# Gathers of a tile ordered by halves of its tokens, x1 laid out copy by copy, and the spread parts reordered

## What was changed

Parts: in the expert choice, the query of head h + 1 now comes ahead of the halves of head h (query columns are double buffered in `attnT`), the softmax comes ahead of the last pick, its exponential and the dealing of experts become parts of their own (`exp`, `deal`), and the tail's last five parts have groups of their own. In the first block TensorE may run ahead in the next block's parts from group 31 on instead of 36. Mixer statistics are formed after every second `out` part, and `norm` writes tile 0 of x1 directly, so one copy of x1 is left instead of two. Gathers: in every tile but the first, the slots of quadrants 0 and 1 come in groups 0 to 31 and those of quadrants 2 and 3 in groups 32 to 63. `turn_over` then lays one piece of x1 per group: the second half's copies in groups 8 to 15 and the next tile's first half in groups 48 to 55.

```diff
--- before.py
+++ after.py
@@ -62,25 +62,34 @@
     + [p for m in range(0, KD, 2)
        for p in ([("gate", m), ("gate", m + 1)] if m else []) + [("branch", m), ("branch", m + 1)]]
     + [("out", n) for n in range(4)] + [("norm", 0), ("norm", 1), ("x1turn", 0), ("x1turn", 1)]
-    + [p for h in range(PH) for p in [("query", h), ("halves", h)] + ([("pick", 0, h // 2)] if h % 2 else [])]
-    + [("softmax", 0), ("gates", 0), ("publish",)]
+
+    + [p for h in range(PH) for p in ([("query", h)] if h < 2 else []) + ([("query", 2)] if h == 2 else [])
+       + ([("query", h + 1)] if 2 <= h < PH - 1 else []) + [("halves", h)] + ([("softmax", 0)] if h == PH - 1 else [])
+       + ([("pick", 0, h // 2)] if h % 2 else [])]
+    + [("exp", 0), ("deal", 0), ("gates", 0)]
 )
 
-TAIL = tuple([p for h in range(PH) for p in [("rank", h)] + ([("pick", 1, h // 2)] if h % 2 else [])] + [("softmax", 1), ("gates", 1)])
-
-
-FIRST = PARTS[:PARTS.index(("query", 0))] + [("begin",)] + [
-    p for h in range(PH) for p in [("query", h), ("halves", h)]
-    + ([("gates0", h // 2 - 1)] if h % 2 == 0 and h > 2 else [])
-    + ([("pick", 0, h // 2), ("softmax0", h // 2)] + ([("gates0", 0)] if h == 1 else []) if h % 2 else [])
-] + [("gates0", 3)]
+TAIL = tuple([p for h in range(PH) for p in [("rank", h)] + ([("softmax", 1)] if h == PH - 1 else [])
+              + ([("pick", 1, h // 2)] if h % 2 else [])] + [("exp", 1), ("deal", 1), ("gates", 1)])
+
+
+FIRST = PARTS[:PARTS.index(("query", 0))] + [("begin",)]
+for _p in PARTS[PARTS.index(("query", 0)):PARTS.index(("softmax", 0))]:
+    FIRST += [("softmax0", _p[2]), _p] if _p[0] == "pick" else [_p]
+    if _p[0] == "query" and _p[1] in (2, 3):
+        FIRST += [("exp0" if _p[1] == 2 else "gates0", 0)]
+    elif _p[0] == "query" and _p[1] in (5, 7):
+        FIRST += [("exp0", (_p[1] - 3) // 2)]
+    elif _p[0] == "halves" and _p[1] in (4, 6):
+        FIRST += [("gates0", _p[1] // 2 - 1)]
+FIRST += [("softmax0", 3), ("pick", 0, 3), ("exp0", 3), ("gates0", 3)]
 LEAD = FIRST[:FIRST.index(("gates0", 0)) + 1]
 FOLLOW = FIRST[len(LEAD):]
 FOLLOW_END = 30
 
 HEAD = 5
-TAIL_AT = [HEAD + 3 * n for n in range(len(TAIL))]
-FIRST_TAIL_AT = [FOLLOW_END + 1 + 2 * n for n in range(len(TAIL))]
+TAIL_AT = [HEAD + 3 * n for n in range(len(TAIL) - 5)] + [HEAD + n for n in (31, 33, 34, 36, 39)]
+FIRST_TAIL_AT = [FOLLOW_END + 1 + 2 * n for n in range(len(TAIL) - 5)] + [FOLLOW_END + n for n in (22, 23, 24, 25, 27)]
 MIX_START = 9
 FIRST_MIX_START = FOLLOW_END + 6
 AHEAD = 3
@@ -88,10 +97,10 @@
 
 _EFFORT = dict.fromkeys(("kv", "qa", "qr", "kr", "vr", "gr", "gate", "out", "query"), 5) | dict.fromkeys(
     ("branch", "ret_out", "norm"), 3) | dict.fromkeys(("scores", "halves", "pick"), 2) | {
-    ("probs", 1, 1): 4, ("turn", 1, 1): 7, ("x1turn", 0): 5}
+    ("probs", 1, 1): 4, ("turn", 1, 1): 7, ("x1turn", 0): 5, ("exp", 0): 4, ("exp0", 3): 4, ("deal", 0): 3, ("gates", 0): 3}
 EFFORT = np.cumsum([_EFFORT.get(p, _EFFORT.get(p[0], 1)) for p in PARTS]).tolist()
 
-FOLLOW_EFFORT = np.cumsum([_EFFORT.get(p[0], 1) for p in FOLLOW]).tolist()
+FOLLOW_EFFORT = np.cumsum([_EFFORT.get(p, _EFFORT.get(p[0], 1)) for p in FOLLOW]).tolist()
 
 PAIRS = [p for p in PARTS if p[0] in ("kv", "qa", "qr", "kr", "vr", "gr", "gate", "out", "query")
          or (p[0] == "branch" and p[1] % 2 == 0)]
@@ -101,7 +110,7 @@
 
 USES = []
 for _p in PARTS:
-    _n = {"scores": 2, "turn": 2, "ret_scores": 2, "ret_out": 2, "x1turn": 2, "norm": 0, "rank": 0, "pick": 0, "softmax": 0, "gates": 0, "probs": 0, "publish": 0}
+    _n = {"scores": 2, "turn": 2, "ret_scores": 2, "ret_out": 2, "x1turn": 2, "norm": 0, "rank": 0, "pick": 0, "softmax": 0, "gates": 0, "probs": 0, "exp": 0, "deal": 0}
     USES += [(*_p, i) for i in range(_n.get(_p[0], 1))]
 USE_AT = {u: n for n, u in enumerate(USES)}
 
@@ -194,7 +203,7 @@
             vr[:, :, :].rearrange("p t n -> p (t n)"), swish.rearrange("p t n -> p (t n)"))]
         onehot = sb("onehot", [P, 2 * QUARTER, TOPK])
         cand = onehot[:, 0:QUARTER, :].rearrange("p s a -> p (s a)").rearrange("p (h c) -> p h c", h=2)
-        queryT = attnT[:, 0:2, :]
+        queryT = attnT[:, :, :].rearrange("p (w a) n -> p w a n", w=2)
         small = sb("small", [P, 32])
         stats = sb("stats", [P, RH, 6])
         mv = sb("mv", [P, RH, 2])
@@ -285,6 +294,14 @@
 
             return at(b, 16 * PLACE.count(PLACE[g]), 16 * PLACE[:g + 1].count(PLACE[g]))
 
+        def slot(b, g):
+
+
+            n = g % TGROUPS
+            if not started(b) and g < TGROUPS:
+                return n * PAIR
+            return n % (TGROUPS // 2) * NQ + n // (TGROUPS // 2) * PAIR
+
         def quadrant(n):
 
             return slice(n * Q, (n + 1) * Q)
@@ -357,7 +374,7 @@
         def _(pool):
             def gathers(b):
                 for g in range(GROUPS):
-                    t, s0 = g // TGROUPS, (g % TGROUPS) * PAIR
+                    t, s0 = g // TGROUPS, slot(b, g)
                     if not started(b) and t == 0:
                         if g % (TGROUPS // 4) == 0:
                             pool.wait_ge(experts_published, g // (TGROUPS // 4) + 1)
@@ -390,7 +407,7 @@
                     if kind == "qa":
                         i = pos[0]
                         if i == 0 and started(b):
-                            act.wait_ge(published, at(b, TILES, 0))
+                            act.wait_ge(published, at(b, 1, 0))
                         copy(qT[:, 2 * i:2 * i + 2, :].rearrange("p j n -> p (j n)"), (*part, 0), b, HD ** -0.5)
                     elif kind in ("qr", "kr"):
                         i = pos[0]
@@ -457,12 +474,12 @@
                             act.wait_ge(experts_published, at(b, TILES, 3))
                         act.activation(kept_scores[h // 4][:, h % 4].rearrange("p a n -> p (a n)"), bank[:, 2 * NK:], ACT.Copy).then_inc(scores_kept, 1)
                     elif kind == "query":
-                        copy(queryT[:, :, :].rearrange("p a n -> p (a n)"), (*part, 0), b)
-                    elif kind == "softmax0":
+                        copy(queryT[:, pos[0] % 2].rearrange("p a n -> p (a n)"), (*part, 0), b)
+                    elif kind == "exp0":
                         q = pos[0]
                         act.wait_ge(first_diff, q + 1)
                         act.activation(topv[:, 2 * q:2 * q + 2, :], topv[:, 2 * q:2 * q + 2, :], ACT.Exp).then_inc(first_exp, 1)
-                    elif kind == "softmax":
+                    elif kind == "exp":
                         t = pos[0]
                         act.wait_ge(gdiff_ready, at(b, TILES, t))
                         act.activation(topv[:, :, :], topv[:, :, :], ACT.Exp).then_inc(gexp_done, 1)
@@ -678,7 +695,7 @@
                             bank = bank_of(*part, i)
                             for k in range(4):
                                 last = pe.transpose(bank[:, k * P:k * P + P],
-                                                    x1n[:, t, (4 * i + k) * P:(4 * i + k + 1) * P], ident)
+                                                    (x1n if t else x1)[:, t, (4 * i + k) * P:(4 * i + k + 1) * P], ident)
                             last.then_inc(bank_full, 1)
                     elif kind == "halves":
                         h = pos[0]
@@ -689,14 +706,14 @@
                         for t in range(TILES):
                             for half in range(2):
                                 last = pe.matmul(bank[:, (t * 2 + half) * P:(t * 2 + half + 1) * P],
-                                                 queryT[:, half, t * P:t * P + P], keys[:, half, :],
+                                                 queryT[:, h % 2, half, t * P:t * P + P], keys[:, half, :],
                                                  start=True, stop=True)
                         last.then_inc(bank_full, 1)
                     yield
 
             def up(b, g):
 
-                t, s0 = g // TGROUPS, (g % TGROUPS) * PAIR
+                t, s0 = g // TGROUPS, slot(b, g)
                 if g % TGROUPS == 0 and started(b):
                     pe.wait_ge(acc_read, at(b, TILES, t - 1))
                 pe.wait_ge(diag_ready, at(b, GROUPS, g + 1))
@@ -722,7 +739,7 @@
                     if own and g <= FOLLOW_END:
                         follow(g, own, own_done)
                     if mix:
-                        spread(g, mix, done, ahead=g >= FIRST_MIX_START or not own, begin=FIRST_MIX_START if own else MIX_START)
+                        spread(g, mix, done, ahead=g > FOLLOW_END or not own, begin=FIRST_MIX_START if own else MIX_START)
                     up(b, g - 1)
 
             own, own_done = mixer(0, FIRST), [0]
@@ -910,17 +927,17 @@
                         dve.scalar_tensor_tensor(out=to, in0=to, scalar=ALPHA,
                                                        in1=bank.rearrange("p (t n) -> p t n", t=TILES),
```

(90 more changed lines are left out.)

## The computation

```python
q = (xt @ w_query).reshape(T, PEER_HEADS, 2, PEER_HALF_DIM)          # 8 heads, 2 halves of 128
half_scores = jnp.einsum("thpd,pnd->thpn", q, sub_keys)
half_vals, half_idx = lax.top_k(half_scores, PEER_TOPK)                # 16 of 128
cand_scores = half_vals[:, :, 0, :, None] + half_vals[:, :, 1, None, :]
top_scores, top_pos = lax.top_k(cand_scores.reshape(T, PEER_HEADS, 256), PEER_TOPK)
experts = jnp.take_along_axis(cand_idx, top_pos, axis=-1)
gates = jax.nn.softmax(top_scores, axis=-1)
...
down = jnp.take(expert_down, eb, axis=0)
up = jnp.take(expert_up, eb, axis=0)
act = jax.nn.gelu(jnp.einsum("phkd,pd->phk", down, xb), approximate=False)
out = jnp.einsum("phk,phkd->pd", gb * act, up)
...
x = layer_norm(DEEPNORM_ALPHA * x + y, ln_ffn_gain[l], ln_ffn_bias[l])
```

## Where the time went without the edit

| what | value |
|---|---|
| median of 3 runs | 3254.27 us (3253.91 to 3256.82) |
| profiled execution | 3256.52 us, span 3253.0 us |
| PE (TensorE matmul) busy | 2307.3 us, 71% |
| DVE (VectorE) busy | 2187.4 us, 67% |
| ACT (ScalarE) busy | 814.1 us, 25% |
| POOL (GpSimd) busy | 1143.0 us, 35% |
| gathers (software queue) | 1073.81 MB, 80.1% of 16 DMA engines' span |
| weights and the rest (q1) | 158.44 MB, 12.2% |
| chain that ended last | DMA 32%, PE 29%, DVE 21%, issue 11% |

### One profiled run, no edit

The page is one execution under the profiler, slowest core; times in us unless marked ns, Lnnn a source line. Parts: engine busy times, 40 slices in busy tenths (PEclk is TensorE's granted clock), DMA queues, the critical chain, the costliest instruction groups (busy, mean ns, idle before and its releaser), DMA issues.

```text
span 3253.0 us, 35761 instructions
## 1 busy us (share of the span) xinstructions
PE 2307.3 (71%) x10624; PEld 1252.9 (39%) x10624; DVE 2187.4 (67%) x5296; ACT 814.1 (25%) x2961; POOL 1143.0 (35%) x1028
## 2 busy tenths in 40 slices
PE   8894566879877568788767568788877554456554
PEld 7793233546545225354434134454534110001000
DVE  1317688885478878766478878866477988765444
ACT  1101232332222223322122223422222222222222
POOL 0002342333342433433333434433333444445442
PEclk9997787989888789899988788888988777777777
DMA  4244998999999999999999999999999999999997
GB/s 181 88 159 189 373 421 344 391 385 413 407 421 382 407 418 421 393 418 421 421 421 405 402 413 407 405 414 421 421 421 419 375 421 421 419 407 420 421 422 322
DMA packets 170553, 1238.80 MB, mean 381 GB/s; under 512 B 18928, under 2 KB 19056, under 8 KB 20208
## 3 DMA queue, kind: packets, MB, share of 16 engines
q0 software_dynamic: 147456, 1073.81, 80.1%
q1 hardware_dynamic: 21744, 158.44, 12.2%
q10 hardware_dynamic: 1152, 4.19, 0.3%
HBM read 1232.17 MB, written 4.19 MB: 380 GB/s over the span
## 4 chain that ended last, share of the span: by engine, by line
DMA 32%; PE 29%; DVE 21%; issue 11%; ACT 4%; POOL 2%; DVEq 0%; POOLq 0%; ACTq 0%; SPq 0%
DMA rows<-rows_dram,expert 31%; PE ps L706 10%; PE ps L565 10%; DVE rows L1117 6%; PE ps L560 3%; PE ps L670 2%; POOL rows L371 2%; PE ps L657 1%; DVE rest L758 1%; DVE laid L1062 1%; ACT diag L487 1%; DVE expert L1054 1%; DVE onehot L964 1%; DVE onehot L969 1%; DVE part_e L971 1%
## 5 line engine op out<-in xcount | busy, mean ns | idle before, releaser
L371 POOL DMA_INDIRECT rows<-rows_dram,expert x1024 | 1142.8, 1116 | 2077.3 <-PE ps L706 1503.5
L1117 DVE CUSTOM_DVE_ANT_0 rows<-rows,laid 128x1024 f32<-128x1024 f32 x1024 | 1223.9, 1224 | 666.7 <-DMA rows<-rows_dram,expert 635.4
L706 PE MATMUL ps<-rows,diag 128*32 128x512 f32 x4096 | 1095.3, 746 | 745.0 <-ACT diag L487 744.5
L706 PEld LDWEIGHTS ps<-rows,diag 128*32 128x32 f32 x4096 | 207.2, 126 | 1489.9 <-ACT diag L487 1040.2
L565 PE MATMUL ps<-xT,weights 128*128 128x256 f32 x2880 | 668.0, 392 | 45.7 <-DVE ret L877 29.2
L565 PEld LDWEIGHTS ps<-xT,weights 128*128 128x128 f32 x2880 | 558.3, 196 | 204.3 <-issue 92.5
L477 ACT ACTIVATE hact<-hdot 128x2 f32<-128x2 f32 x512 | 103.9, 203 | 1887.5 <-DVE hdot L1117 1887.0
L487 ACT ACTIVATE diag<-const,hact 128x32 f32<-128x32 f32 x1024 | 272.7, 313 | 97.0 <-PE ps L706 80.9
L480 ACT ACTIVATE hact<-hact,gate 128x1 f32<-128x1 f32 x1024 | 245.6, 287 | 16.8
L560 PEld LDWEIGHTS ps<-weights,xT 128*128 128x128 f32 x1152 | 133.9, 196 | 13.1 <-issue 12.9
L560 PE MATMUL ps<-weights,xT 128*128 128x128 f32 x1152 | 136.6, 280 | 0.0
(11 more groups left out here) (145 smaller groups left out, 1426.2 us busy)
## 6 DMA issues: line engine op xcount, KB each, us to landing
weights<-weights_dram SPq DMA_DIRECT2D x140, 1024.0 KB, 9.1
rows<-rows_dram,expert POOLq DMA_INDIRECT x1024, 15.6
xT<-xT_dram SPq DMA_DIRECT2D x4, 1024.0 KB, 7.8
x1n<-xn_dram SPq DMA_DIRECT2D x4, 1024.0 KB, 13.5
out_dram<-x ACTq DMA_DIRECT2D x8, 512.0 KB, 8.6
par<-par_dram SPq DMA_DIRECT2D x1, 2308.0 KB, 14.9
const<-const_dram SPq DMA_DIRECT2D x1, 730.0 KB, 8.1
keys<-keys_dram SPq DMA_DIRECT2D x1, 128.0 KB, 14.7
```

The source lines that it names most:

```text
L371: pool.indirect_dma_start(out=rows[:, buf].rearrange("p a d -> p (a d)"), out_offset=None, in_=rows_d, in_offset=bass.IndirectOffsetOnAxis ...
L706: last = pe.matmul(acc[quadrant((s0 + i) % NQ), t, n * 512:n * 512 + 512], diag[:, g % 2, i, :], rows[:, buffer(g, i), 1, n * 512:n * 512 ...
L1117: ins = dve.tensor_tensor_reduce(rows[:, buf, 0, :], rows[:, buf, 0, :], laid[:, first + i, :], 1.0, 0.0, ALU.mult, ALU.add, hdot[:, g % D ...
```

## On the chip

New time over old: 0.9979, so close to no change.

The changed kernel takes 3247.63 us (median of 17 runs, 3244.73 to 3252.37) against 3254.79 us before (17 runs beside them). The ratio is 0.9979, with a 95% interval of 0.9971 to 0.9986: about 7 us faster. The forecast was 3227 us and 27 us faster. The time lies inside the stated range, but the gain is a quarter of the forecast one.

The account below looks back on a forecast made before the run. From about 300 us the kernel is bound by moving expert rows at 421 GB/s, with 86 us run dry. Terms 11 + 4 + 14 + 2 = 31 us, taken as 27, give 3227 us, range 3198 to 3250.

Parts of the forecast that it names:

- the first tile: Start of the gather stage: 11 us from starting TensorE's projections singly, 4 us from the new query and halves order.
- the last turn: Last turn between tiles: 2 us gained by dealing out copies of x1 one a group.
- the lead-in: Before 300 us: 2 us gained, as one copy of x1 and statistics of 2.5 us drop out.
- the three block ends: At the ends of blocks: 4 us gained each, from x1 copies laid one a group and split deals.
- one TensorE burst at 525 us: Dip at 500 to 550 us, 15 us: starting three projections one at a time from group 31 gives 11 us back.
- the new order of query and halves: Rest of the first tile: with a second query buffer it shortens TensorE's waits, 4 us gained.
- the price of the bunches: At 2550 us: 375 of 421 GB/s, 5.5 us, read as the cost of laying x1 in two bunches.
- its way to be slower: Groups 112 to 120: added copies and query work delay releases 5 us more per block end, 3268 us; chance of slower 0.08.

## Looking back

### Why the prediction was right about the first tile and wrong about the block ends

The prediction took the expert transfers as the bound (421 GB/s when they stream), counted 86 us in which they stood still after 300 us, and gave each part of the change a share of it. That frame held: the shortfall of all stages together fell by 8 us by these rounded figures and the profiled span by 7.5 us. By term: the first tile was to give 15 us and gave 15, the last turn 2 and gave 3, the lead-in 2 and gave 5; after 3200 us 2 us were lost that no term had. What failed was the term of the three block ends: 12 us of gain were forecast, and from 800 to 2625 us, in the steady blocks with these ends, 13 us were lost. The Trainium skill, in DMA: Bandwidth & Descriptors, section Specifications, gives 435 GB/s as the fabric's ceiling; the 421 of these windows lie just under it. The same page, in the section Where 436 GB/s comes from, gives about 358 GB/s as HBM's limit for one NeuronCore, half of a stack's 716, and says that this side binds transfers between HBM and SBUF; these gathers from HBM ran at 421 with one core of the chip at work, so for this case the measurement decides.

**The first tile, right in its sum and its burst, and half luck in the rest.** The prediction gave 11 us to breaking up one TensorE burst at 525 us, and 4 us to the new order of query and halves: 15 us. The stretch from 300 to 800 us went from 389 to 402 GB/s, which is 15 us less shortfall. Cut finer, in GB/s:

| stretch | before | changed | only the run-ahead changed | all new parts, old order of gathers |
|---|---|---|---|---|
| 300 to 450 us | 396 | 419 | 400 | 417 |
| 450 to 600 us | 379 | 407 | 409 | 403 |
| 600 to 800 us | 391 | 386 | 390 | 384 |

The burst lies in the second stretch, whose shortfall fell by 10 us. (The three stretches add up to 16 us, the whole to 15, by rounding.) With only TensorE's run-ahead changed, one condition in the kernel before, it fell by 11 us there, and the kernel took 3246.88 us, a ratio of 0.9981: the matmuls that free ring buffers then come between the three projections and not after them. The other 8 us were won from 300 to 450 us, where the run-ahead does nearly nothing and the new parts do it with the old order of gathers as well. There the kernel before shows the wait that the prediction meant, VectorE idle for 8.94 us until the scores of a query part were there:

```profile
379.54 8.15 PE L565 MATMUL ps<-xT,weights 128*128 128x256 f32 x32
...
387.73 0.60 ACT L385 ACTIVATE attnT<-ps 128x512 f32<-128x512 f32 x1 [7.48 <-PE ps L565]
...
391.20 0.30 DVE L754 MAX8 val<-ps 128x8 f32<-128x128 f32 x1 [8.94 <-ACT merged L458]
```

In the changed kernel VectorE has no such wait from 375 to 450 us. Whether that is all of the 8 us was not tried alone. From 600 to 800 us the new parts lost 2 us again, so the 4 us forecast for the rest of the tile came out as 6 by one gain twice as large and one loss that had no term of its own.

**The last turn, right.** 2 us were foreseen; the last block's stretch went from 419 to 421 GB/s, 3 us.

**The lead-in, wrong in cause.** 2 us were foreseen from one copy and some statistics less; the first gather did not start sooner (GpSimd's wait for the first experts ended after 293.5 us before and 293.9 us changed). What moved was 1.95 MB of weights, fetched from 250 to 300 us, ahead of the first gathers: 4.6 us of transfer at 421 GB/s. That this term has the right sign is luck.

**The three block ends, wrong.** A block end is where the next block's experts must be ready and x1 is laid for the next tile. The prediction gave the three of them 4 us of gain each. It read the 375 GB/s from 2550 to 2600 us as the price of laying x1 in two bunches of 5.5 us, which the change deals out one copy a group. The trace of before speaks against that, and a finer look would have shown it:

```profile
2570.00:2580.00 10.00, 7.32 (x20) 1.47 (x22) 9.75 (x24) 3.15 (x14) 2.93 (x2) 0.51 0.70 268
2580.00:2590.00 10.00, 6.63 (x30) 1.25 (x26) 8.50 (x15) 3.25 (x14) 7.20 (x6) 1.00 0.88 338
...
2585.00:2590.00 5.00, 2.01 (x10) 0.38 (x8) 4.88 (x9) 1.22 (x5) 4.08 (x4) 1.00 1.00 413
...
2590.00:2600.00 10.00, 3.63 (x8) 0.56 (x8) 9.79 (x15) 1.21 (x5) 3.23 (x4) 0.67 1.01 426
2600.00:2610.00 10.00, 6.86 (x24) 1.45 (x24) 8.65 (x15) 3.65 (x15) 8.47 (x6) 0.65 1.01 421
```

The transfers fall short from 2570 to 2585 us. The bunches are laid from 2585.6 to 2599.2 us, by the timeline:

```profile
2584.35 1.23 DVE L1117 CUSTOM_DVE_ANT_0 rows<-rows,laid 128x1024 f32<-128x1024 f32 x1 [1.38 <-DMA rows<-rows_dram,expert]
...
2585.62 5.56 DVE L1062 COPY laid<-x 32x1024 f32<-32x1024 f32 x8
...
2593.62 5.58 DVE L1062 COPY laid<-x 32x1024 f32<-32x1024 f32 x8
```

While they run, the rate is 413 and 426 GB/s, and it stays at 421 behind them; just ahead of them VectorE waited 1.38 us for a transfer. It had caught up, and the bunches used slack. The loss came earlier, in the crowd before them: the top-16 searches, picks and deals of the next block's experts, about 8 us each, between groups whose two dot products take 2.3 us. From 2570 to 2580 us VectorE was busy 9.75 of 10 us and no dot product waited for a transfer, so work added there delays the release of buffers. With all new parts and the copies placed well (below) the steady blocks' shortfall was 43 us, as in the kernel before: neither the spread copies nor the split deals gave any of the 12 us.

**The main cause of the outcome.** The change moved eight copies from that slack into that crowd, groups 112 to 119 of a block's 128. There the distance from one group to the next went from 2.3 to 3.1 us where nothing else stood between. From the group behind the third pick to the group behind the gates of the third block, nine groups, VectorE took 54.4 us (2510.45 to 2564.88) in the changed kernel and 49.0 us (2501.47 to 2550.44) with the new parts and the old laying; seven of the eight copies lie in between, 0.8 us each. Nine groups of 2.1 MB move in 45 us at 421 GB/s, so VectorE was the slower of the two there either way. Over the steady blocks the shortfall rose from 43 to 56 us. With the same eight copies laid in the tile's last four groups and nothing else moved, it fell to 43 us and the kernel took 3237.83 us (ratio to before 0.9947; the change as made has 0.9979). With the old order and laying and all the new parts it took 3239.26 us, and with the new order and laying and the old parts it was 0.35% slower than before (3267.61 against 3257.71 us). So the parts alone gain about 13 us, and the badly placed copies take back 7 to 10 of them by the middle of the ratios, 2 to 15 by their intervals.

The run with the copies moved shifts them at the turn between a block's two tiles as well. Where the time is lost is seen from when GpSimd issues the first gather of a group, in us:

| gather | changed | copies moved | changed behind by |
|---|---|---|---|
| block 1, group 112 | 967.3 | 967.0 | 0.3 |
| block 2, group 16 | 1157.7 | 1153.2 | 4.5 |
| block 2, group 112 | 1731.0 | 1725.5 | 5.5 |
| block 3, group 16 | 1909.3 | 1901.7 | 7.6 |
| block 3, group 112 | 2484.0 | 2478.1 | 5.9 |
| block 4, group 16 | 2653.6 | 2643.5 | 10.1 |

Across the three block ends the changed kernel falls back by 4.2, 2.1 and 4.2 us, which adds up to the 10 us. Over the stretches between, with the other moved copies in them, it loses 1.0 us and gains 1.7.

The prediction had this mechanism as its way to be slower, with 5 us at each block end, which is close to its size: 13 us of shortfall over three ends. What failed was its reading of the dip as the price of the bunches; from it came the opposite sign in the sum and a chance of 0.08 for this way.

**The new order of parts at the block ends** gained nothing there that can be seen: the steady blocks read 411 GB/s with it and without it (with the old laying in both). Spacing the last two halves parts two groups further apart gave 3243.87 us, 0.9972 (0.9963 to 0.9982), not told apart from the change as made.

**What stays open.** The order by halves with well-placed copies (0.9947, 0.9934 to 0.9961) and the old order with bunched copies (0.9957, 0.9944 to 0.9971) are not told apart: the idea of the change, that x1 can be laid copy by copy, is shown neither to pay nor to cost by itself. Whether the copies in groups 8 to 15 cost anything was not tried alone.

### What to carry to other kernels

Before work is spread out, ask which engine waits at the place it leaves and at the place it goes to: two lumps of 5.6 us in slack cost no transfer time, and eight pieces of 0.7 us in a crowded stretch cost 3 to 4 us at each block end. Look at a dip in windows of 10 us beside the timeline before blaming the largest thing near it, since the shortfall may end where that thing begins. Where the engine that frees a ring's buffers also runs other work, look for several independent parts in one burst: here one condition that let TensorE start them singly and earlier was worth 6 us.

### What the runs showed of the hardware that was not expected

With the gathers ordered by halves, the line that adds up the rows on TensorE showed 1184.2 us busy in the changed kernel and 1171.1 us with the copies moved, against 1112.6 us in the old order with the new parts, for the same 4096 matmuls:

```profile
L723 PE MATMUL ps<-rows,diag 128*32 128x512 f32 x4096 | 1184.2, 728 | 696.5 <-ACT diag L504 696.0
```

With the old parts it is 1176.0 us in the new order of gathers and 1095.3 in the old one, so the difference goes with the order. The mean of one is no longer (728 and 722 ns against 743), so by the profile, which models where a matmul ends, they overlap less. In the old order successive groups write different pairs of 32-column strips, in the new one the same pair for half a tile; that this is the reason is my reading, not tested. It cost no time that can be seen: with the copies moved the kernel had this longer busy time and took 3237.83 us, one of the two fastest.
